# First-level masks and transposes of a block inverse, made per half block from the scores

**Profiler page.** One profiled execution on the slowest core, in us unless ns is written; L12 is line 12 of the kernel. 1 busy time (PEld: TensorE's weight loads), 2 busy tenths in 40 slices (PEclk: granted clock), 3 DMA queues, 4 the chain that ended last, 5 costly groups with the idle time before them and its releaser, 6 DMA issues.

```text
span 813.0 us, 33507 instructions; the slowest of 8 cores (804.3 to 813.0 us)
## 1 busy us (share of the span) xinstructions
PE 750.9 (92%) x15396; PEld 678.8 (83%) x15396; DVE 500.0 (61%) x829; ACT 428.2 (53%) x809; POOL 121.5 (15%) x217
## 2 busy tenths in 40 slices
PE   2969899999998999999989999989989999999995
PEld 2868889889888888988879898978788998989874
DVE  5575566566565565656757745846766565656565
ACT  4873474563652663843735822434665454535475
POOL 1171140140150150241130100140000000000000
PEclk9989999999998999999999999998999999999998
DMA  8831020030030030020012214052436565565742
GB/s 212 217 91 36 3 94 18 4 106 4 4 106 4 4 106 5 29 81 5 4 54 82 81 54 121 9 166 77 157 124 200 173 201 183 171 213 153 247 154 78
DMA packets 49561, 77.82 MB, mean 96 GB/s; under 512 B 4331, under 2 KB 35980, under 8 KB 49420
## 3 DMA queue, kind: packets, MB, share of 16 engines
q1 hardware_dynamic: 47376, 74.84, 30.3%
q10 hardware_dynamic: 2044, 0.84, 0.5%
HBM read 74.41 MB, written 1.64 MB: 94 GB/s over the span
## 4 chain that ended last, share of the span: by engine, by line
PE 84%; ACT 5%; DVE 5%; issue 4%; DMA 1%; SPq 0%; ACTq 0%; DVEq 0%
PE pre_ps L496 10%; PE pre_ps L498 8%; PE pre_ps L497 8%; PE pre_ps L575 6%; PE pre_ps L1674 5%; PE pre_ps L1677 5%; PE pre_ps L1678 5%; PE pre_ps L1711 4%; PE pre_ps L1714 4%; PE pre_ps L1715 4%; PE pre_ps L634 2%; PE pre_ps L548 2%; PE pre_ps L1531 2%; PE pre_ps L515 2%; PE pre_ps L561 2%
## 5 line engine op out<-in xcount | busy, mean ns | idle before, releaser
L496 PE MATMUL pre_ps<-pre_h_hi,pre_w_hi 128*128 128x256 f32 x576 | 179.8, 312 | 11.5 <-DVE pre_vz L954 6.3
L498 PE MATMUL pre_ps<-pre_h_hi,pre_w_lo 128*128 128x256 f32 x576 | 166.1, 288 | 4.0 <-issue 4.0
L497 PE MATMUL pre_ps<-pre_h_lo,pre_w_hi 128*128 128x256 f32 x576 | 166.4, 289 | 0.3 <-issue 0.3
L496 PEld LDWEIGHTS pre_ps<-pre_h_hi,pre_w_hi 128*128 128x128 f32 x576 | 112.9, 196 | 22.1 <-DVE pre_vz L954 6.6
L498 PEld LDWEIGHTS pre_ps<-pre_h_hi,pre_w_lo 128*128 128x128 f32 x576 | 113.3, 197 | 2.2 <-issue 2.2
L497 PEld LDWEIGHTS pre_ps<-pre_h_lo,pre_w_hi 128*128 128x128 f32 x576 | 113.4, 197 | 1.1 <-issue 1.1
L2019 DVE TENSOR_TENSOR w_first<-raw,w_first 128x1024 fp32r<-128x1024 f32 x55 | 67.0, 1220 | 29.0 <-ACT w_first L1804 28.9
L1804 ACT ACTIVATE w_first<-raw 128x1024 fp32r<-128x1024 f32 x55 | 57.9, 1054 | 39.8 <-PE pre_ps L1674 36.7
L575 PE MATMUL pre_ps<-pre_xs,pre_ax 32*32 32x32 f32 x5120 | 55.0, 195 | 8.4 <-issue 8.0
L575 PEld LDWEIGHTS pre_ps<-pre_xs,pre_ax 32*32 32x32 f32 x5120 | 49.2, 105 | 15.9 <-issue 9.9
L1126 POOL TENSOR_TENSOR pre_h_lo<-pre_xt,pre_h_hi 128x256 fp32r<-128x256 f32 x56 | 45.6, 835 | 100.2 <-ACT pre_h_hi L698 100.2
(11 more groups left out here) (308 smaller groups left out, 1808.4 us busy)
## 6 DMA issues: line engine op xcount, KB each, us to landing
raw<-in_w_ff_up SPq DMA_DIRECT2D x32, 512.0 KB, 4.1
raw<-in_w_ff_down SPq DMA_DIRECT2D x32, 512.0 KB, 4.6
pre_xt<-in_x_t SPq DMA_DIRECT2D x32, 256.0 KB, 3.5
pre_xt<-in_w_in SPq DMA_DIRECT2D x11, 512.0 KB, 4.4
raw<-in_w_out SPq DMA_DIRECT2D x8, 512.0 KB, 4.6
raw<-in_w_gate SPq DMA_DIRECT2D x8, 512.0 KB, 3.6
pre_kkr<-in_x SPq DMA_DIRECT2D x6, 512.0 KB, 3.5
pre_cum<-in_x SPq DMA_DIRECT2D x6, 512.0 KB, 3.8
```

Source lines behind the costliest of these rows:

```text
L496: T.matmul(dst, wh, hi[:, k, :], start=(k == 0), stop=False)
L497: T.matmul(dst, wh, lo[:, k, :], start=False, stop=False)
L498: mm = T.matmul(dst, wl, hi[:, k, :], start=False, stop=(k == DK - 1))
```

**Timings so far.**

- median of 3 runs: 820.86 us (819.35 to 823.15)
- profiled execution, its time: 814.83 us
- its span, slowest core (core 0): 813.0 us
- spans of the eight cores: 804.3 to 813.0 us
- mean granted TensorE clock of the cores: 0.977 to 0.985
- TensorE busy: 750.9 us (92%)
- VectorE busy: 500.0 us (61%), 829 instructions
- ScalarE busy: 428.2 us (53%)
- GpSimd busy: 121.5 us (15%), 217 instructions
- TensorE's share of the chain that ended last: 84%

**Reference program.**

```python
def step(state, inp):
    r_t, w_t, k_t, v_t, kk_t, a_t = inp
    sa = jnp.einsum('bhvk,bhk->bhv', state, -kk_t)
    state = (state * w_t[:, :, None, :] + sa[..., None] * (kk_t * a_t)[:, :, None, :]
             + v_t[..., None] * k_t[:, :, None, :])
    return state, jnp.einsum('bhvk,bhk->bhv', state, r_t)
xs = tuple(jnp.swapaxes(t, 0, 1) for t in (r, decay, k, v, kk, a))
_, y = lax.scan(step, jnp.zeros((B, H, N, N), jnp.float32), xs)
```

**Modification.** At the first level the mask is no longer applied to the whole of `xs`. For each half block, `up` is made straight from the scores in PSUM, with a second row mask `qfirst` (`qmask` times the level mask), which GpSimd makes after `qmask`; each half of `ax` is transposed for itself. Level 0 waits for `turned1` instead of `m0`; the steps `up0` and `m0` are gone. The other levels are as they were.

```diff
-TAIL_DVE = (["beta_t0", "init0", "corner0", "ak0", "beta_t1", "init1", "up0", "m0", "corner1", "ak1", ...
+TAIL_DVE = (["beta_t0", "init0", "first0", "turned0", "corner0", "ak0", "beta_t1", "init1", "first1", "turned1", "corner1", "ak1", ...
-TAIL_POOL = ["qmask0", "qmask1"]
+TAIL_POOL = ["qmask0", "qfirst0", "qmask1", "qfirst1"]
...
-        qmask = x64[:, 0, 0:HEADS // 2, :].rearrange("p q (h t) -> p (q h) t", t=SUB)
+        qmask, qfirst = (x64[:, 0, i * (HEADS // 2):(i + 1) * (HEADS // 2), :].rearrange("p q (h t) -> p (q h) t", t=SUB) for i in range(2))
...
# TensorE, level
-                    after(tl_dve, f"m{l}")
+                    after(tl_dve, f"m{l}" if l else "turned1")
...
# VectorE, mask
                         V.tensor_tensor(of_quads(xs[:, u * HEADS:(u + 1) * HEADS, :]), ab(0, SUB), of_quads(qmask), ALU.mult).then_inc(
                             tl_dve.mark(f"init{u}"), 1)
-                        if u:
-                            own("init1")
-                            mask_and_turn(0)
+                        after(tl_pool, f"qfirst{u}")
+                        half = slice(u * HEADS, (u + 1) * HEADS)
+                        V.tensor_tensor(of_quads(up[:, half, :]), ab(0, SUB), of_quads(qfirst), ALU.mult).then_inc(tl_dve.mark(f"first{u}"), 1)
+                        own(f"first{u}")
+                        V.transpose(flat(ax[:, half, :]), flat(up[:, half, :])).then_inc(tl_dve.mark(f"turned{u}"), 1)
...
# GpSimd, tail
                         if u:
                             pool.wait_ge(*tl_dve.done(b, "init0"))
+                            pool.wait_ge(*tl_pool.done(b, "qfirst0"))
...
                         G.tensor_tensor(qmask.rearrange("p (a f) t -> p a f t", a=2), mask, qrow, ALU.mult).then_inc(tl_pool.mark(f"qmask{u}"), 1)
+                        pool.wait_ge(*tl_pool.done(b, f"qmask{u}"))
+                        if u:
+                            pool.wait_ge(*tl_dve.done(b, "first0"))
+                        G.tensor_tensor(qfirst, qmask, cst("level_mask")[:, 0:SUB].unsqueeze(1).broadcast_to([P, HEADS, SUB]), ALU.mult).then_inc(
+                            tl_pool.mark(f"qfirst{u}"), 1)
```

More of the change, by code:

```diff
@@ L230 @@
 TAIL_ACT = (["alpha_t0", "v_t0", "alpha_t1", "v_t1", "q", "x21", "bp0", "kt0", "bp1", "kt1"])
-TAIL_DVE = (["beta_t0", "init0", "corner0", "ak0", "beta_t1", "init1", "up0", "m0", "corner1", "ak1", *(f"{s}{l}" for l in range(1, LEVELS) for s in ("x", "up", "m")),
+TAIL_DVE = (["beta_t0", "init0", "first0", "turned0", "corner0", "ak0", "beta_t1", "init1", "first1", "turned1", "corner1", "ak1", *(f"{s}{l}" for l in range(1, LEVELS) for s in ("x", "up", "m")),
              "one", "inv_t", "inv", "x64", "turn0", "kp0", "state00", "state01", "turn1", "kp1", "state10", "state11"])
-TAIL_POOL = ["qmask0", "qmask1"]
+TAIL_POOL = ["qmask0", "qfirst0", "qmask1", "qfirst1"]
 REST_F = [18, 19, 14, 15, 16, 17, 0, 1, 2, 3, 13]
```

**After the run.** About level: a run takes 0.46% more time than it did.

| | before | after |
|---|---|---|
| median of 20 runs | 818.79 us | 822.59 us |
| profiled execution, its span (slowest core) | 813.0 us | 817.8 us |
| mean granted TensorE clock of the cores | 0.977 to 0.985 | 0.979 to 0.986 |
| VectorE busy, instructions | 500.0 us, 829 | 501.1 us, 845 |
| GpSimd busy, instructions | 121.5 us, 217 | 133.2 us, 233 |

The kernel became a little slower: ratio 1.0046, 95% interval 1.0028 to 1.0064, which is 3.8 us (2.3 to 5.2) of 818.79.

The account below looks back on a forecast made before the run. It took TensorE, busy 92% of the span, to set the pace. A 5.7 us loss at the front of half 1 less 1.8 us regained at the first level made 3.9, taken as 3.6: 824.5 us, range 820.0 to 828.0.

Parts of the forecast that it names:

- the evacuation had no slack: Front of half block 1: TensorE's transposes wait for `ak0`, which ends at 182.95 us; they start at 183.01.
- it comes 0.82 us later, 5.7 us in all: Front of half 1: two operations ahead delay `ak0` and TensorE by 0.42 + 0.04 + 0.36 us in each of seven blocks.
- the first level gives back 1.6 to 1.9 us: First level of the inverse: half 1's mask and transpose end some 0.65 us earlier, removing TensorE's wait, minus 1.6 to 1.9 us.
- GpSimd's second row of masks costs nothing: GpSimd's second mask, 0.6 us, is ready before `init0` and in half 1 three microseconds early, so adds no time.
- a little is absorbed by later waits of TensorE: Later waits of TensorE may take up a little of the 3.9 us sum, so 3.6 was taken.
- The total: Whole kernel: 5.7 - 1.8 = 3.9 us slower, taken as 3.6, giving 824.5 us.
- The way to the other side: Front of half 1: `ak0` ends just before 183.01 by chance, existing waits swallow the stall; 1.9 us won, kernel takes 819 us.

**Why the prediction was right in its total, and where it missed.**

The main cause of the slowdown: VectorE's mask and transpose of half 0 now stand ahead of the last operation that empties PSUM for that half (the evacuation `ak0`), for which TensorE waits before it transposes half 1, and that evacuation had no slack. TensorE starts those transposes 790 ns later behind its last projection matmul (mean distance 918 instead of 128 ns), in each of seven tails: 5.5 us. With only these two operations added to the kernel before, the same 918 ns appeared, and the time rose by a ratio of 1.0047 (1.0021 to 1.0073). With both moved behind the evacuation it was 131 ns and a ratio of 0.9999 (0.9977 to 1.0022).

- That the evacuation had no slack: right. Before the change it ended at 182.95 us of the span and TensorE's transposes began at 183.01. Its delay was passed on in full: 0.80 us for the evacuation, 0.79 us for TensorE; with the transpose alone moved behind the evacuation, 332 of the 790 ns were left, which the added mask still costs.
- That it comes 0.82 us later, 5.7 us in all: right, 0.80 us and 5.5 us. From the start of the added mask it was 0.44 us to the start of the transpose, which waits for its result, and 0.37 more to the next operation (0.46 and 0.36 were estimated); the transpose lasted 0.45 us, where 0.44 was estimated. The estimate held because halving takes away only the part that grows with the size. The Trainium skill ("VectorE: DVE Perf Modes", The TRN2 errata) gives (N + 151) / 0.96 ns for an fp32 tensor_tensor of N elements. The trace agrees: 692 ns at 512, where that makes 691, and at 256, where it makes 424, the mask that was there before took 424 ns and the added one 415, each with one operand in PSUM.
- That the first level gives back 1.6 to 1.9 us, the time that TensorE was shown waiting for the transposed mask: this step failed. At the first level these waits did go, and mask and transpose do end earlier, but the gain was 0.109 us per tail, 0.8 us in all. Of the 1.9 us, 0.19 stood at the last level of the last tail, where nothing was changed. The other 1.7 us, seven times 0.24, were idle time of the weight loads. Where TensorE goes from 128x128 matmuls to 32x32 ones, the first of the level starts 209 ns behind the last of the projections although nothing is waited for, against 120 ns between two projection matmuls; about half of each 0.24 us lay under that. The transposes of half 1, which are 128x128 too, started 128 ns behind a projection matmul in the kernel before, so going over from projections to other matmuls does not cost this by itself. The Trainium skill ("TensorEngine Tiling (Array Packing)", Key Properties) says that a change of tiling mode drains TensorE; the trace agrees, with these 209 ns.
- That GpSimd's second row of masks costs nothing: right. It took 0.73 us instead of the estimated 0.6 and in half 0 was done 1.6 us early. With it alone, added to the kernel before, the ratio was 0.999 (0.9965 to 1.0015).
- That a little is absorbed by later waits of TensorE: not shown. Behind the two places nothing is won back where TensorE changes from one kind of matmul to another: those distances add 0.1 us in all. Between projection matmuls a few tenths of a us over the whole kernel can't be told from the scatter. With the terms as measured that makes 5.5 - 0.8 + 0.1 = 4.8 us. The runs give 3.8 us with an interval of 2.3 to 5.2, which holds both 4.8 and the predicted 3.6.
- The total: a rise of 3.6 us was forecast and 3.8 measured. That it came so near is in part luck: a gain taken too large by about 1 us made the sum too small, an absorption that the traces don't show took off 0.3 more, and the time measured came out below the 4.8 us of the start times, though within its interval. The time itself, forecast as 824.5 us, was 822.59; the forecast started from the 820.86 us of three runs, where 20 runs gave 818.79.
- The way to the other side, that the stall is swallowed by waits that exist anyway and only the 1.9 us are won: it did not happen, as the stall was passed on in full. And with the stall taken away the start times show a gain of 0.8 us, not 1.9.

What stays open is whether the first-level gain reaches the time: the kernel without the stall showed it in the start times, but its time was that of the kernel before (ratio 0.9999), and 0.8 us is less than the runs resolve.

**What to carry to other kernels.**

Splitting work in halves to shorten one wait puts the first half's share somewhere else in an in-order queue. Look at what stands behind it there: the last instruction that frees a buffer for the bottleneck engine should come first, and work that only a later step needs behind it. Price a wait not by the idle time shown for a weight load but by the start-to-start distance of the matmuls around it, against the same transition where nothing is waited for.

**What the runs showed of the hardware.**

- From the last 128x128 matmul to the first 32x32 one, start to start, it takes 209 ns (208 to 210 in all 56 cases of the changed kernel, where nothing was waited for), and 120 ns is usual between projection matmuls of 256 columns.
- The 32x32 transpose on VectorE took 711 ns for 512 elements per partition and 445 for 256: 266 ns less, not half.
- On VectorE an instruction that reads other data starts 0.34 us behind a 0.42 us one, that is 0.08 before its end; one that waits for its result starts 0.44 behind the 0.41 us mask (185.41 to 185.85), 0.03 after its end.
- On GpSimd the second row mask (128x256, fp32) took 0.73 us, and 1.00 us in all eight tails of the run in which it started within 0.01 us of a VectorE multiply that reads two SBUF operands (the kernel with both operations of half 0 behind the evacuation). Why it took longer there was not tested.
